# A one-core decoder layer: small float32 matmuls issued in column halves, rebuilt first steps, angle doublings on GpSimd

**Profile.** The page is one execution under the profiler, slowest core; times in us unless marked ns, Lnnn a source line. Parts: engine busy times, 40 slices in busy tenths (PEclk is TensorE's granted clock), DMA queues, the critical chain, the costliest instruction groups (busy, mean ns, idle before and its releaser), DMA issues.

```text
span 618.3 us, 10036 instructions
## 1 busy us (share of the span) xinstructions
PE 587.4 (95%) x3559; PEld 499.7 (81%) x3559; DVE 510.2 (83%) x757; ACT 427.8 (69%) x638; POOL 39.0 (6%) x64
## 2 busy tenths in 40 slices
PE   2899999999989899999999999999999999999787
PEld 2888888889989899788788877888788877888675
DVE  4999957688897565758999989998999989999842
ACT  6559777747876934385877787777977778777551
POOL 6002122000011100030000000000000000000000
PEclk9899999999999999999999999999999999999999
DMA  9995424233423466532799999999999999999101
GB/s 241 301 345 183 128 95 137 74 131 124 132 91 135 136 195 237 183 136 69 263 327 353 380 351 312 356 367 359 340 308 346 393 363 316 328 369 366 51 0 69
DMA packets 55429, 145.13 MB, mean 235 GB/s; under 512 B 10049, under 2 KB 10658, under 8 KB 55394
## 3 DMA queue, kind: packets, MB, share of 16 engines
q1 hardware_dynamic: 55050, 144.49, 67.2%
q0 software_dynamic: 288, 0.17, 0.4%
q10 hardware_dynamic: 56, 0.01, 0.0%
HBM read 143.60 MB, written 1.05 MB: 234 GB/s over the span
## 4 chain that ended last, share of the span: by engine, by line
PE 77%; DVE 8%; ACT 7%; issue 5%; DMA 1%; SPq 1%; POOL 0%; ACTq 0%; DVEq 0%
PE pj L1436 18%; PE pj L1438 17%; PE pj L1437 17%; PE sc L1436 4%; PE sc L1438 4%; PE sc L1437 4%; ACT whi L544 2%; DVE wlo L873 2%; PE tp L1858 1%; PE sc L1582 1%; PE ov L1601 1%; PE sc L1573 1%; PE pj L1802 1%; DVE al L900 1%; ACT ee L736 1%
## 5 line engine op out<-in xcount | busy, mean ns | idle before, releaser
L873 DVE TENSOR_TENSOR wlo<-raw,whi 128x2048 fp32r<-128x2048 f32 x134 | 304.8, 2286 | 28.9 <-ACT whi L544 28.6
L544 ACT ACTIVATE whi<-raw 128x2048 fp32r<-128x2048 f32 x134 | 256.2, 1916 | 36.7 <-PE pj L1438 16.5
L1436 PE MATMUL pj<-whi,hgh 128*128 128x512 f32 x256 | 103.5, 404 | 0.0
L1438 PE MATMUL pj<-whi,hgl 128*128 128x512 f32 x256 | 101.2, 395 | 0.0
L1437 PE MATMUL pj<-wlo,hgh 128*128 128x512 f32 x256 | 101.0, 394 | 0.0
L1436 PE MATMUL pj<-whi,ah 128*128 128x512 f32 x160 | 64.6, 404 | 2.1 <-DVE al L900 2.1
L1438 PE MATMUL pj<-whi,al 128*128 128x512 f32 x160 | 63.2, 395 | 0.0
L1437 PE MATMUL pj<-wlo,ah 128*128 128x512 f32 x160 | 63.1, 394 | 0.0
L1438 PEld LDWEIGHTS pj<-whi,hgl 128*128 128x128 f32 x256 | 48.2, 188 | 11.3
L1436 PEld LDWEIGHTS pj<-whi,hgh 128*128 128x128 f32 x256 | 48.5, 190 | 10.3 <-DVE hgl L912 0.5
L1437 PEld LDWEIGHTS pj<-wlo,hgh 128*128 128x128 f32 x256 | 48.3, 189 | 10.0
(11 more groups left out here) (327 smaller groups left out, 1019.5 us busy)
## 6 DMA issues: line engine op xcount, KB each, us to landing
raw<-in_w_exp_gate_dram SPq DMA_DIRECT2D x64, 512.0 KB, 4.6
raw<-in_w_exp_up_dram SPq DMA_DIRECT2D x64, 512.0 KB, 6.0
raw<-in_w_exp_down_dram SPq DMA_DIRECT2D x64, 512.0 KB, 5.3
raw<-in_w_in_dram SPq DMA_DIRECT2D x44, 512.0 KB, 4.9
raw<-in_w_attn_up_dram SPq DMA_DIRECT2D x8, 512.0 KB, 4.5
raw<-in_w_out_dram SPq DMA_DIRECT2D x8, 512.0 KB, 4.8
raw<-in_w_ple_gate_dram SPq DMA_DIRECT2D x8, 512.0 KB, 5.4
raw<-in_w_ssm_up_dram SPq DMA_DIRECT2D x4, 512.0 KB, 4.4
```

The lines of the kernel that those rows point to most:

```text
L544: e.activation(whi[:, i % NSPL, :], raw[:, i % NRAW, :], ACT.Copy).then_inc(hi_done, 1)
L873: w.tensor_tensor(wlo[:, i % NRAW, :], raw[:, i % NRAW, :], whi[:, i % NSPL, :].bitcast(F32), ALU.subtract).then_inc(lo_done, 1)
L1436: m.matmul(o, lh, rh, start=start, stop=False, skip_group_check=True)
L1438: return m.matmul(o, ll, rh, start=False, stop=stop, skip_group_check=True)
```

**Old kernel.**

| | before |
|---|---|
| median of the timed runs, us | 622.82 |
| time of the profiled execution, us | 620.02 |
| its span, us | 618.3 |
| mean granted clock of TensorE | 0.997 |
| TensorE busy, us | 587.4 (95%) |
| VectorE busy, us | 510.2 (83%) |
| ScalarE busy, us | 427.8 (69%) |
| GpSimd busy, us | 39.0 (6%) |
| share of the chain that ended last: TensorE, VectorE, ScalarE | 77%, 8%, 7% |

**Computes.**

```python
h = rms_norm(x, attn_norm_g)                       # x is 256 x 1024
q, k, v, u, g = split(h @ w_in)                    # w_in is 1024 x 5632; u has 512 columns
q, k = rms_norm(q, q_norm_g), rms_norm(k, k_norm_g)   # over heads of 64
o = (softmax(q1 k1) - lam * softmax(q2 k2)) @ v    # 8 heads, causal
# state space: 32 groups of 64 complex states, 16 channels
dt = exp(log_step); ab = exp(lam_re * dt) * (cos(lam_im * dt) + 1j * sin(lam_im * dt))
st[t] = ab * st[t - 1] + bb @ u[t];  y = Re(c @ st) + d * u
z = gelu(y); z = z * sigmoid(z @ w_glu + b_glu)
x = x + (sigmoid(gA) * (z @ w_ssm_up) + sigmoid(gB) * (o @ w_attn_up)) @ w_out
logits = rms_norm(x) @ w_router                    # 4 groups of 8 experts, top 1, then top 2
x = x + moe(rms_norm(x));  x = x + sigmoid(rms_norm(x) @ w_ple_gate) * (p @ w_ple)
```

**Change tried.** Small float32 products that were 128 output rows wide (chunk inputs, chunk outputs, router logits) are issued as two matmuls, one for each 64 rows; the attention scores keep their matmuls but alternate between the two halves of the input rows. In the first steps the squares and the scaling of x are shared between ScalarE and VectorE, TensorE does 18 matmuls whose results nobody reads, the first piece is loaded ahead of the small tensors and split in halves, and its product is taken in two parts. The doublings of the angle go from VectorE to GpSimd, and `qk_norm(0)` stands ahead of the tables instead of behind five of them. The transposes of p, the spread of lambda and the small loads of b and c move to later places.

```diff
-        xt_banks0 = [pj[:, k // 2, 512 * (k % 2):512 * (k % 2) + 512] for k in range(4)]
+        xt_banks0 = [sc[:, 0, :], sc[:, 1, :], pj[:, 1, 0:512], pj[:, 1, 512:]]
...
             for t in range(T):
                 sp.dma_start(xin[:, t], xd[:, t]).then_inc(x_in, 16)
+            load(0, plain(pre[0]))
             sp.dma_start(gains[:, 0, :], a["attn_norm_g"][0].rearrange("(p c) -> p c", c=KC)).then_inc(vec_in, 16)
             sp.dma_start(lamq[:], a["lam_qk"].rearrange("o m d -> o (m d)")).then_inc(vec_in, 16)
...
-            for n in range(N_PRE):
+            for n in range(1, N_PRE):
                 load(n, plain(pre[n]))
-                if n == 1:
+                if n == 4:
                     sp.dma_start(pst[:], a["p"][0, 0].rearrange("(t p) d -> p t d", p=P)).then_inc(p_in, 16)
+                if n == 3:
                     for i, nm in enumerate(("ssm_b_re", "ssm_b_im")):
...
+            pool.wait_ge(pw_first, 1)
+            half = [rt[:, 0, 16 * i:16 * i + 16] for i in range(3)]
+            for i in range(LEVELS):
+                c, s = pw[:, 0, i, :], pw[:, 1, i, :]
+                st.add(g.tensor_tensor(half[0], c, c, ALU.mult))
+                st.add(g.tensor_tensor(half[1], s, s, ALU.mult))
+                st.do(g.tensor_tensor(half[2], c, s, ALU.mult))
+                st.do(g.tensor_scalar(pw[:, 1, i + 1, :], half[2], 2.0, None, ALU.mult))
+                ins = g.tensor_tensor(pw[:, 0, i + 1, :], half[0], half[1], ALU.subtract)
+                if i < LEVELS - 1:
+                    st.do(ins)
+            ins.then_inc(pw_done, 1)
...
             act.wait_ge(x_in, 32)
-            square_sums((xn[:, 0], xn[:, 1]), xin, 0, xsq)
-            split_hi(0)
+            e.activation(xn[:, 0], xin[:, 0], ACT.Square, accum_out=nrm[:, 0:1]).then_inc(xsq, 1)
+            act.wait_ge(xrs, 1)
+            e.activation(xn[:, 1], xin[:, 1], ACT.Copy, scale=nrm[:, 1:2]).then_inc(xnd, 1)
+            act.wait_ge(vec_in, 32)
+            def chunks_hi(filled, banks, gain, ks=range(4)):
+                for k in ks:
+                    act.wait_ge(filled, k + 1)
+                    for q in range(2):
+                        c = 2 * k + q
+                        e.activation(ah[:, c, :], banks[k][:, q * S:q * S + S], ACT.Copy,
+                                     scale=gains[:, gain, c:c + 1]).then_inc(ah_done, 1)
+            act.wait_ge(raw_in[0], 32)
+            e.activation(whi[:, 0, 0:PIECE // 2], raw[:, 0, 0:PIECE // 2], ACT.Copy).then_inc(hi_first, 1)
+            chunks_hi(xt_pe, xt_banks0, 0, (0,))
+            e.activation(whi[:, 0, PIECE // 2:], raw[:, 0, PIECE // 2:], ACT.Copy).then_inc(hi_done, 1)
...
+            split_hi(2)
+            split_hi(3)
             act.wait_ge(th_done, 1)
             e.activation(ss[:, 3, :], ss[:, 1, :], ACT.Exp)
             e.activation(ss[:, 5, :], ss[:, 4, :], ACT.Sin)
...
                     u4_evac()
+                    act.wait_ge(pt_pe, 1)
+                    e.activation(pth[:], tp[:].rearrange("p (c s) -> p c s", c=2), ACT.Copy).then_inc(pth_done, 1)
                 if n in (6, 9, 11, 13):
                     t_evac((6, 9, 11, 13).index(n))
...
+            dve.wait_ge(x_in, 32)
+            w.tensor_tensor_reduce(out=xn[:, 1], in0=xin[:, 1], in1=xin[:, 1], scale=1.0, scalar=0.0, op0=ALU.mult,
+                                   op1=ALU.add, accum_out=nrm[:, 1:2]).then_inc(xsq_dve, 1)
+            dve.wait_ge(xrs, 1)
+            w.tensor_scalar(xn[:, 0], xin[:, 0], nrm[:, 0:1], None, ALU.mult).then_inc(xnd, 1)
+            def first_lo(cut, hi, lo):
+                dve.wait_ge(hi, 1)
+                w.tensor_tensor(wlo[:, 0, cut], raw[:, 0, cut], whi[:, 0, cut].bitcast(F32), ALU.subtract)\
+                    .then_inc(lo, 1)
+            def chunks_lo(base, banks, gain, done, ks=range(4)):
+                for k in ks:
+                    dve.wait_ge(ah_done, base + 2 * k + 2)
+                    for q in range(2):
+                        c = 2 * k + q
+                        ins = w.scalar_tensor_tensor(
+                            out=al[:, c, :], in0=banks[k][:, q * S:q * S + S], scalar=gains[:, gain, c:c + 1],
+                            in1=ah[:, c, :].bitcast(F32), op0=ALU.mult, op1=ALU.subtract)
+                    if k % 2:
+                        ins.then_inc(done[k // 2], 1)
+                    elif base == 0 and k == 0:
+                        ins.then_inc(al_first, 1)
+            first_lo(slice(0, PIECE // 2), hi_first, lo_first)
...
-            split_lo(1)
+            dve.wait_ge(lam_exp, 1)
+            st.do(w.tensor_tensor(lams[0:1, 0:1], lams[0:1, 2:3], lams[0:1, 3:4], ALU.subtract))
+            w.tensor_scalar(lams[0:1, 0:1], lams[0:1, 0:1], LAM_INIT, None, ALU.add).then_inc(lam_sum, 1)
+            split_lo(2)
...
             st.add(w.memset(magt[:, :, 0:1], 0.0))
             st.add(w.tensor_copy(pw[:, 0, 0, :], V(7)))
-            st.do(w.tensor_copy(pw[:, 1, 0, :], V(5)))
-            for i in range(LEVELS):
-                c, s = pw[:, 0, i, :], pw[:, 1, i, :]
-                st.add(tt_(V(18), c, c, ALU.mult))
-                st.add(tt_(V(19), s, s, ALU.mult))
-                st.do(tt_(V(20), c, s, ALU.mult))
-                st.add(tt_(pw[:, 0, i + 1, :], V(18), V(19), ALU.subtract))
-                ins = w.tensor_scalar(pw[:, 1, i + 1, :], V(20), 2.0, None, ALU.mult)
-                st.do(ins)
-            split_lo(2)
-            dve.wait_ge(pth_done, 1)
-            tt_(ptl[:], tp[:].rearrange("p (c s) -> p c s", c=2), pth[:].bitcast(F32), ALU.subtract)\
-                .then_inc(ptl_done, 1)
+            w.tensor_copy(pw[:, 1, 0, :], V(5)).then_inc(pw_first, 1)
...
+            qk_norm(0)
+            dve.wait_ge(pw_done, 1)
             for i in range(5):
                 table(i)
             split_lo(6)
-            qk_norm(0)
             dve.wait_ge(lam_pe, 1)
...
+            def idle_work(n):
+                for _ in range(n):
+                    m.matmul(tp[:, 0:P], ones[:], upper[:], start=True, stop=True)
             pe.wait_ge(consts, 8)
-            pe.wait_ge(small_in, 160)
-            pe.wait_ge(ls_done, 1)
-            m.transpose(ov[:, 0:80], smt[:], ident[0:80, 0:80]).then_inc(small_pe, 1)
+            idle_work(15)
...
-                for t in range(T):
-                    ins = m.transpose(tp[:, c * S + t * P:c * S + t * P + P], pst[:, t, c::2], ident[:])
-            ins.then_inc(pt_pe, 1)
-            for h in range(2):
-                ready(P_U + h)
-                if h == 0:
-                    pe.wait_ge(pj_read[0], 1)
-                    pe.wait_ge(pj_read[1], 1)
-                by_width(P_U + h, G_U, (ah, al), (h, 2), range(4), True)
+            idle_work(3)
+            def first_half(cs):
+                wh, wl = split(P_U)
+                for blk in range(4):
+                    for c in cs:
+                        ins = mm3(pj[:, G_U % 2, blk * S:blk * S + S], wh[:, c, blk * P:blk * P + P],
+                                  wl[:, c, blk * P:blk * P + P], ah[:, c, :], al[:, c, :],
+                                  start=(c == 0 and blk % 2 == 0), stop=False)
+                return ins
+            pe.wait_ge(lo_first, 1)
+            pe.wait_ge(al_first, 1)
+            first_half((0, 1))
+            pe.wait_ge(small_in, 160)
+            pe.wait_ge(ls_done, 1)
+            m.transpose(ov[:, 0:80], smt[:], ident[0:80, 0:80]).then_inc(small_pe, 1)
+            ready(P_U)
+            pe.wait_ge(pj_read[0], 1)
+            first_half((2, 3)).then_inc(piece_used, 1)
+            ready(P_U + 1)
+            pe.wait_ge(pj_read[1], 1)
+            by_width(P_U + 1, G_U, (ah, al), (1, 2), range(4), True)
...
                     for jj in range(4):
                         c0 = 256 * r + NCH * jj
-                        ins = m.matmul(sc[:, 1, c0:c0 + NCH], bt[:, r, jj, :], u4[:, k, jj, :], start=True, stop=True)
+                        for q in HALVES:
+                            ins = m.matmul(sc[q, 1, c0:c0 + NCH], bt[:, r, jj, q], u4[:, k, jj, :], start=True,
+                                           stop=True)
                 ins.then_inc(bu_full, 1)
...
                 for jj in range(4):
                     c0 = 256 * (k % 2) + NCH * jj
-                    m.matmul(ov[:, c0:c0 + NCH], tm[:, jj, :], u4[:, k, jj, :], start=True, stop=False,
-                             skip_group_check=True)
+                    for q in HALVES:
+                        m.matmul(ov[q, c0:c0 + NCH], tm[:, jj, q], u4[:, k, jj, :], start=True, stop=False,
+                                 skip_group_check=True)
                     for r in range(2):
                         x0 = 256 * r + NCH * jj
-                        ins = m.matmul(ov[:, c0 + 1:c0 + NCH], cz[:, r, jj, 1:, :].rearrange("p n h -> p (n h)"),
-                                       rs[:, k % 2, x0:x0 + NCH - 1], start=False, stop=(r == 1),
```

(83 more changed lines are left out.)

**Estimate beforehand.** TensorE was taken to bound the kernel where the change acts, with VectorE close behind. Gains of 6 + 2.6 + 3.8 + 1.2 + 0.5 = 14.1 us, less 2, took 622.8 to about 611 us, range 605 to 618.

**After the run.** New time over old: 0.9923, so faster.

| | before | after |
|---|---|---|
| median of seven timed runs each, us | 621.32 | 617.12 |
| span of the profiled execution, us | 618.3 | 615.8 |
| mean granted clock of TensorE | 0.997 | 0.988 |
| TensorE busy, us | 587.4 | 588.6 |
| VectorE busy, us | 510.2 | 507.7 |

The ratio after to before is 0.9923 (95% interval 0.990 to 0.9947). The kernel became about 4 us faster; 12 were forecast, and the time lies inside the stated range of 605 to 618 us only by its upper end.

A forecast was written before the change was run, and what follows sets the result against it.

The forecast's parts named there:

- The input product ends about 6 us earlier: First steps: faster scaling and transposes and an earlier first product, less piece 1's wait for its split, bring about 6 us.
- The first product: Start of the input product: needing two of eight chunks and half a split, it begins near 12 instead of 17.14 us.
- The filler: Ahead of the 16 transposes: unread products raise TensorE's clock, so the transposes take 1.7 instead of 3.6 us.
- The halves: Products split in two, 68 ns for 108: chunk inputs 2.6 us less, chunk outputs 3.8, router logits 1.2 in all.
- The scores: Attention scores, alternating between halves of the input rows: 0.5 us less.
- Minus 2 us: Deduction up to 60 us: VectorE is close behind TensorE, and its first q norm waits on squares and GpSimd before the tables.
- The sum: All gains together: 6 + 2.6 + 3.8 + 1.2 + 0.5 = 14.1 us, before 2 are taken off.
- The rival: Halved products: halves don't overlap, each record keeps its 108 ns, and the kernel takes 637.5 us; chance of slower 0.04.
- The doublings leave VectorE: Angle doublings: they leave VectorE, which must keep up; no size was given.

The follow-up runs named there:

- the kernel with the later loads: The changed kernel with its norm of the first q put back and the loads of b and c behind piece 5 instead of piece 3: 613.66 us.

**Why the prediction was off.**

The forecast was 611 us: 6 us from the first steps, 8.1 from the halves, less 2 for VectorE. Measured were 617.12 us, 4.2 us below the 621.32 of before.

**The main cause** is the new place of one instruction. VectorE's norm of the first q was put ahead of the five table steps, and there it waits 3.13 us for a root that GpSimd gives at 47.96 us. Before, the tables filled that time. With this instruction alone put back the kernel took 612.22 us, 4.9 us less by the medians and 3.9 by the ratios; with it between the tables and the next split, 613.08 us. All else of the change was in both. The place costs 4 to 5 us where the forecast had set 2 aside, and no other term is as large. It ate the lead of the first steps: the change and the halves alone have the same ratio to the kernel before, 0.992 and 0.991. The rest of the shortfall is the smaller terms below.

Point by point:

- *The input product ends about 6 us earlier.* It ended 5.3 us earlier (25.11 against 30.39 us). The first product was put near 12 us and came at 12.62, 4.5 us earlier. The filler (matmuls whose results nobody reads) does what it should: the 16 transposes took 3.58 us, in records of 0.42 us, and now take 1.15 and 1.05 us in two groups of eight, in records of 0.27. The Trainium skill (TensorE: Matmul & The Clock Gate, What's actually happening) calls the throttled state the default, from which activity releases the engine; the trace agrees, with 0.42 us for the filler's early records, 0.28 for its last and 0.27 for the transposes behind it. The filler also did what stood in no term: the product for u had a granted clock of 0.57 from 17 to 21 us and now has 1.00, and the lead grew by 1.5 us there, of which a wait of 0.5 us for the split of the next piece and a small transpose took 0.8 back by the end of the product. That the total came so near to 6 is in part luck.
- *The halves: 2.6 + 3.8 us for chunk inputs and outputs, 1.2 for the logits.* Right for the chunks, and half of it for the logits. With the halves alone the stretch from the first chunk inputs to the first transposed outputs took 69.96 instead of 76.31 us, 6.35 less. The records of the logits took 1.29 us less, but the lead grew by 0.6 there: behind the first set TensorE waits. The kernel took 615.66 us, 6.2 less than the kernel before beside it. The reading that carried this was a neighbour's row: a product that already went 64 wide on alternate halves at 34 ns a record. The Trainium skill (TensorEngine Tiling (Array Packing), Key Properties) says that different tiles can load weights and multiply in parallel; the trace agrees with 34 ns a record, against 108 at full width.
- *The scores: 0.5 us.* Nothing: eight records in 0.86 us before and after. They were 64 rows deep before; their order did not matter.
- *Minus 2 us because VectorE is close behind and its norm waits.* This is the step that failed. The mechanism was named and its size was not worked out. It is a term of about 4 to 5 us (617.12 to 612.22 by the medians, 3.9 by the ratios; in the traces TensorE is 1.0 and 5.2 us ahead at the second set of chunk kernels). That it is more than 2 could have been read from the trace before: VectorE reached the tables at 45.15 us, the squares of the first q ended at 48.3, the root took until 51.65, and the tables were the only work of 6 us that needed neither. A norm ahead of them would have stood 6.5 us in that kernel. Moving the start 5 us earlier moved the root by 3.7 us, to 47.96, but VectorE came to the norm no later, at 44.86, so 3.13 us were left.
- *The sum, 14.1 us before the deduction.* With the norm put back the kernel took 9.6 us less than the 621.83 us of the kernel before beside it. In its trace TensorE was 10.0 to 10.1 us ahead of the kernel before from 265 to 580 us, and the other 4.0 us can be found: 1.0 is the start (5.0 instead of 6 in this execution), 0.3 the transposes of p, which before stood in a pause of TensorE and now stand between products, 0.2 a longer wait for ScalarE's expansion near 46 us, 1.4 a new wait for ScalarE's expansion of c at 78.5 us, 0.5 the scores and 0.6 the logits. The last stretch of that execution gave 1.5 us back at half clock (granted clock 0.66 from 580 to 585 us), which the profiled execution before did not have.
- *The rival, halves that keep 108 ns a record, at 637.5 us.* It did not happen: 32 records in 1.08 us.
- *The doublings leave VectorE.* Named without a price. With them back on VectorE (and the norm in its old place) the kernel took 615.59 instead of 612.22 us: 3.4 us by the medians, 2.0 by the ratios, of the 3 us or so that the first steps bring beside the halves. Without this relief the low part of piece 3 is late, and TensorE waited 2.34 us for it.

Why a wait of 3 us on another engine costs 4 to 5: the first steps alone, with all products at full width, show it. Their lead of 4.0 us at 69.91 us turned into 1.3 behind at 79.19, by 1.76 us of waiting for VectorE's first rotation (it turns the scanned states by the tables, and the chunk outputs need it) and by the clock, which was granted at 0.74 and 0.58 in the two stretches of 5 us from 70 us on. That kernel took 623.75 us, slower than the one it was to improve.

The changed kernel lost its lead in another order: TensorE waited 1.9 us at 46 us for ScalarE, which got piece 6 only at 37.38 us, and had a granted clock of 0.82 and 0.84 behind that; at 71 us the wait for the rotation was then 0.9 us only. This early wait is not the norm's: piece 6 was late before VectorE reached the norm at 44.86 us, and with the first steps alone, where the norm has the same new place, piece 6 came at 36.63 us and the wait was 0.7 us with the clock at 1.00. In both kernels VectorE worked without a pause from the norm to the rotation, which ended at 71.6 and 71.8 us, against 67.6 with the norm put back, and TensorE waited for it; without the early loss the changed kernel would only have come to that wait sooner. Why piece 6 came later in one execution than in the other stays open.

**What to carry to other kernels.**

When an engine's queue is reordered, ask of each moved instruction when its input is ready, not only when its output is wanted: work that waits for nobody belongs ahead of it. Before a lead at the start is counted at the end, look for the first place where the engine that gained it meets a second engine that did not; here that was the rotation at 71 us. And a float32 product of 128 output rows with only some 64 moving columns is worth issuing as two halves: look for a neighbour that already runs so, and take its time per record.

**What the runs showed of the hardware that was not expected.**

- A wait of TensorE of about 2 us can cost more than itself, and need not. Half the full clock (1.2 GHz) came with or right behind waits of 1.9, 1.76 and 2.34 us in three of these kernels; behind the wait of 2.55 us in the kernel with the later loads it did not come. Between 198 and 212 us every one of the eight profiled executions has a wait of 1.97 or 1.98 us. The half clock came within 2 us of its end in four of them (0.66 in the stretch in the changed kernel) and not in the other four, the kernel before among them (1.00).
- The root of the first q, over 16 columns, keeps GpSimd busy for 2.95 us; the one over 2 columns took 0.71.
- The issue of one load of b in small packets held its queue for 12.13 us in the changed kernel, behind four pieces of weights; behind two pieces, in the kernel before, it was 5.13 us.
- Of GpSimd's doublings, most steps took 0.2 to 0.3 us, but two took 2.25 and 2.09 us while VectorE ran a split of 2.3 us.
